# Head pair 2's ranks 0 to 7 lend too: 24 lender slots in pairs, every three slots

**Trace summary.** The page is one execution under the profiler, slowest core; times in us unless marked ns, Lnnn a source line. Parts: engine busy times, 40 slices in busy tenths (PEclk is TensorE's granted clock), DMA queues, the critical chain, the costliest instruction groups (busy, mean ns, idle before and its releaser), DMA issues.

```text
span 372.7 us, 5455 instructions; the slowest of 8 cores (366.9 to 372.7 us)
## 1 busy us (share of the span) xinstructions
PE 278.0 (75%) x2051; PEld 171.9 (46%) x2051; DVE 216.5 (58%) x473; ACT 112.7 (30%) x284; POOL 110.3 (30%) x100
## 2 busy tenths in 40 slices
PE   2978988738879968397388566179978977667776
PEld 1565667425445755375256311033425644343434
DVE  1231459882465149936989999989982212122245
ACT  3130413302223012103044163033546433333423
POOL 1000000791001129202603643243773644342000
PEclk9996989968998999869959966765999999998999
DMA  7999999999999999999998999999999999999992
GB/s 199 320 327 337 339 348 346 343 343 339 316 330 287 311 335 342 345 336 325 310 312 281 317 315 347 334 347 358 282 343 334 339 334 340 339 345 332 320 345 99
DMA packets 18162, 119.65 MB, mean 321 GB/s; under 512 B 2954, under 2 KB 3338, under 8 KB 4062
## 3 DMA queue, kind: packets, MB, share of 16 engines
q0 software_dynamic: 9744, 61.82, 49.5%
q1 hardware_dynamic: 8208, 57.28, 45.9%
q10 hardware_dynamic: 184, 0.20, 0.3%
HBM read 126.42 MB, written 0.26 MB: 340 GB/s over the span
## 4 chain that ended last, share of the span: by engine, by line
DVE 32%; PE 28%; DMA 27%; issue 5%; ACT 3%; another core or an unknown queue 2%; SPq 1%; POOL 0%; DVEq 0%; POOLq 0%
DMA ring<-in_experts,idx 21%; DVE ring L1201 7%; DMA ring<-in_ada_mix 7%; PE ps L1408 4%; DVE found L1123 4%; PE ps L1340 4%; DVE ring L853 4%; PE ps L1396 2%; DVE extra L1201 2%; PE ps L1492 1%; PE ps L1294 1%; PE ps L1461 1%; DVE hot_p L1181 1%; PE ps L1619 1%
## 5 line engine op out<-in xcount | busy, mean ns | idle before, releaser
L604 POOL DMA_INDIRECT ring<-in_experts,idx x44 | 51.8, 1177 | 62.4 <-PE ps L1619 36.1
L1619 PE MATMUL ps<-ring,diag 128*64 128x512 f32 x148 | 44.1, 704 | 22.5 <-ACT diag L785 22.5
L1201 DVE SCALAR_TENSOR_TENSOR ring<-ring,hf_tok 128x1024 f32<-128x1024 f32 x37 | 45.3, 1224 | 23.5 <-DMA ring<-in_experts,idx 21.1
L853 DVE SCALAR_TENSOR_TENSOR ring<-ring,silu_row 128x1024 f32<-128x1024 f32 x24 | 33.8, 1455 | 0.0
L1619 PEld LDWEIGHTS ps<-ring,diag 128*64 128x64 f32 x148 | 9.8, 154 | 48.6 <-ACT diag L785 42.5
L780 ACT ACTIVATE gel<-dot 128x1 f32<-128x1 f32 x48 | 9.7, 201 | 62.8 <-DVE ring L1201 44.3
L768 ACT ACTIVATE u_t<-ps 128x1024 f32<-128x1024 f32 x16 | 16.2, 1024 | 21.7 <-PE ps L1677 21.6
L1340 PE MATMUL ps<-w_kva,x_t 128*128 128x192 f32 x96 | 20.8, 375 | 2.0 <-DVE w_kva L872 2.0
L1619 PE MATMUL ps<-extra,diag 128*64 128x512 f32 x44 | 14.9, 782 | 8.5 <-ACT diag L785 8.1
L1340 PEld LDWEIGHTS ps<-w_kva,x_t 128*128 128x128 f32 x96 | 18.7, 221 | 4.8 <-issue 3.5
L1218 DVE TENSOR_TENSOR pair_diag<-ps,lent_g 128x128 f32<-128x128 f32 x8 | 2.3, 292 | 31.8 <-PE ps L1692 24.4
(11 more groups left out here) (307 smaller groups left out, 507.9 us busy)
## 6 DMA issues: line engine op xcount, KB each, us to landing
ring<-in_ada_rows SPq DMA_DIRECT2D x12, 1024.0 KB, 26.0
ring<-in_ada_mix SPq DMA_DIRECT2D x8, 1024.0 KB, 25.4
ring<-in_w_gate SPq DMA_DIRECT2D x8, 1024.0 KB, 28.3
ring<-in_wq SPq DMA_DIRECT2D x8, 1024.0 KB, 19.1
ring<-in_w_poolx SPq DMA_DIRECT2D x4, 1024.0 KB, 14.1
ring<-in_w_out SPq DMA_DIRECT2D x4, 1024.0 KB, 10.7
x_t<-in_x_t SPq DMA_DIRECT2D x3, 1024.0 KB, 20.3
ring<-in_uqk SPq DMA_DIRECT2D x2, 1024.0 KB, 31.1
```

Source lines behind the costliest of these rows:

```text
L604: g.indirect_dma_start(out=spot(s)[:, :], out_offset=None, in_=a["experts"], in_offset=at, bounds_check=EXPERTS - 1, oob_is_err=False).the ...
L853: ins = v.scalar_tensor_tensor(out=rows[:, n, :], in0=rows[:, n, :], scalar=1.0, in1=silu_row[:, :], op0=ALU.mult, op1=ALU.mult, accum_out ...
L1201: v.scalar_tensor_tensor(out=u, in0=u, scalar=1.0, in1=hf_tok[:, :], op0=ALU.mult, op1=ALU.mult, accum_out=dot[:, s:s + 1]).then_inc(dot_r ...
L1619: ins = mm(ps[half * OWN:(half + 1) * OWN, 2, :], weights, rows[:, half * D // 2:(half + 1) * D // 2], start=(s == SUM_ORDER[0]), stop=(s ...
```

**Starting point.**

| | before |
|---|---|
| time, median of 3 | 373.79 us (373.29 to 375.76) |
| profiled execution, its own time | 374.45 us |
| its span, slowest core (core 2) | 372.7 us (366.9 to 372.7 over the 8 cores) |
| busy: TensorE, VectorE, ScalarE, GpSimd | 278.0, 216.5, 112.7, 110.3 us |
| DMA over the span | 119.65 MB, mean 321 GB/s |
| chain that ended last: VectorE, TensorE, DMA | 32%, 28%, 27% |

**Task.**

```python
def chunk(xc):
    n_tok = xc.shape[0]
    q = (xc @ peer_wq).reshape(n_tok, PEER_HEADS, 2, PEER_HALF)
    s = jnp.einsum('thpc,pnc->thpn', q, peer_keys).astype(jnp.float32)
    s_top, i_top = lax.top_k(s, PEER_TOPK)
    cand = s_top[..., 0, :, None] + s_top[..., 1, None, :]
    cand_idx = i_top[..., 0, :, None] * N_KEYS + i_top[..., 1, None, :]
    best, pos = lax.top_k(cand.reshape(n_tok, PEER_HEADS, PEER_TOPK * PEER_TOPK), PEER_TOPK)
    experts = jnp.take_along_axis(
        cand_idx.reshape(n_tok, PEER_HEADS, PEER_TOPK * PEER_TOPK), pos, axis=-1)
    g = jax.nn.softmax(best, axis=-1).astype(xc.dtype)
    u = peer_u[experts]
    v = peer_v[experts]
    a = jax.nn.gelu(jnp.einsum('thkd,td->thk', u, xc), approximate=False) * g
    return jnp.einsum('thk,thkd->td', a, v)
```

**Change tried.** Ranks 0 to 7 of head pair 2 become lenders as well. The list of lent ids grows from 2048 to 3072, with a column block of 128 kept apart (`ASIDE`, set to -1) and the ids that search it behind; head pair 0 still searches the first 2048 only. There are 24 lender slots in pairs, at every third slot from 25 on, and a single plain slot between two pairs, 11 in all (`ADD_SLOTS`). Such a slot's dot and weight are made as before, but its `v` row is multiplied and added into `added` on VectorE, and TensorE takes `added` in once at slot 61. The one-hot gate products are made for 24 ranks in place of 16, over three banks of PSUM. The order of slots becomes: head pair 0, eight ranks of head pair 2, one of head pair 3, then the pairs with head pair 3 between them, then the last four of head pair 3. Some buffers move (`ranks`, `hot_row`, `hot_r`, `silu_gate`), and the column gain of the last norm comes by one product with a row instead of eight with diagonals.

```diff
@@ -107,35 +107,45 @@
 SQUARES_AT = [1, 2, 4, 5]
 X_PART = [-(-(k + 1) * KEYS // CHUNK) - 1 for k in range(KC)]
 ALONE = 8
-LENDER = 1
+LENDER, MORE = 1, 2
+MORE_RANKS = 8
 LENT = TOPK * P
+ASIDE = P
+MORE_AT = LENT + ASIDE
+TAIL = MORE_AT + MORE_RANKS * P
+RANKS = TOPK + MORE_RANKS
 EXPERTS = NK * NK
 ASKS = {1: 0, 0: TOPK, 2: TOPK + 8, 3: 2 * TOPK + 8}
 NASK = 3 * TOPK + 8
-EARLY_PAIRS = 0
-PAIRS = EARLY_PAIRS + TOPK // 2
-PAIR_AT = [28 + 4 * (n // 2) + n % 2 for n in range(2 * PAIRS)]
-LEND_AT = PAIR_AT[2 * EARLY_PAIRS:]
-_own = iter([(hg, k) for hg in (0, 2, 3) for k in range(TOPK)])
-PLAN = [(LENDER, LEND_AT.index(s)) if s in LEND_AT else next(_own) for s in range(SLOTS)]
+LENT_ASK = {0: LENT, 2: TAIL, 3: TAIL + TOPK}
+LENT_W = TAIL + 2 * TOPK
+PAIRS = RANKS // 2
+PAIR_AT = [25 + 3 * (n // 2) + n % 2 for n in range(RANKS)]
+_own = iter([(hg, k) for hg in (0, 2, 3) for k in range(MORE_RANKS if hg == MORE else 0, TOPK)])
+_lent = iter([(LENDER, k) for k in range(TOPK)] + [(MORE, k) for k in range(MORE_RANKS)])
+PLAN = [next(_lent) if s in PAIR_AT else next(_own) for s in range(SLOTS)]
 IDX_MADE = [0, 2, LENDER, 3]
 GATE_MADE = [0, 2, 3]
-SUM_ORDER = []
+DOT_SLOTS = [_s for _s in range(SLOTS) if _s not in PAIR_AT]
+ADD_SLOTS = [_s for _s in DOT_SLOTS if PAIR_AT[0] < _s < PAIR_AT[-1]]
+TURNED = [_s for _s in DOT_SLOTS if _s not in ADD_SLOTS]
+FREE_ORDER = []
 for _s in range(SLOTS):
     if _s not in PAIR_AT:
-        SUM_ORDER.append(_s)
+        FREE_ORDER.append(_s)
     if _s in PAIR_AT[3::2] or _s == PAIR_AT[-1] + 2:
         _b = PAIR_AT.index(_s) // 2 - 1 if _s in PAIR_AT else PAIRS - 1
-        SUM_ORDER += PAIR_AT[2 * _b:2 * _b + 2]
-DOT_SLOTS = [_s for _s in range(SLOTS) if _s not in PAIR_AT]
-SUM_AT = [SUM_ORDER.index(_s) for _s in range(SLOTS)]
+        FREE_ORDER += PAIR_AT[2 * _b:2 * _b + 2]
+SUM_ORDER = [_s for _s in FREE_ORDER if _s not in ADD_SLOTS]
+SUM_AT = {_s: SUM_ORDER.index(_s) for _s in SUM_ORDER}
 PIECES = 5
-FINAL_ROWS, BORROW_2, ROUTE_3, FRONT_ROWS, LEND, ASK, HOT_ROWS, LATE_ROWS = 2, 3, 6, 7, 10, 11, 14, PAIR_AT[-1] + 3
+FINAL_ROWS, BORROW_2, ROUTE_3, FRONT_ROWS, LEND, ASK, HOT_ROWS, LATE_ROWS = 2, 3, 6, 7, 10, 11, 14, SLOTS - 3
 PARTS = 3
 HOT_N = 16
 HOT_CHUNKS = OWN // HOT_N
 HOT_AT = [14, 15, 18, 22]
-HOT_SUMS = [15, 18, 22, 26]
+HOT_SUMS = [15, 18, 22, 24]
+HOT_BANKS, HOT_W = (0, 1, 3), 6
...
@@ -500,7 +515,11 @@
             if EXTRA <= s < SPOTS:
                 wait_free(eng, NCH + s - EXTRA)
             elif s >= SPOTS:
-                eng.wait_ge(v_used, s - SPOTS + 1)
+                freed = FREE_ORDER[s - SPOTS]
+                if freed in ADD_SLOTS:
+                    eng.wait_ge(add_used, ADD_SLOTS.index(freed) + 1)
+                else:
+                    eng.wait_ge(v_used, SUM_AT[freed] + 1)
...
@@ -779,10 +801,14 @@
                 act.wait_ge(dot_ready, dots + 1)
                 step.link(f(gel[:, s:s + 1], dot[:, s:s + 1], ACT.Gelu))
                 act.wait_ge(gate_ready, GATE_MADE.index(hg) + 1)
+                if s in ADD_SLOTS:
+                    f(weight[:, s:s + 1], gel[:, s:s + 1], ACT.Copy, scale=gate[:, hg, k:k + 1]).then_inc(diag_ready, 1)
+                    return
                 step.link(f(weight[:, s:s + 1], gel[:, s:s + 1], ACT.Copy, scale=gate[:, hg, k:k + 1]))
-                if dots >= 4:
-                    act.wait_ge(v_used, SUM_AT[DOT_SLOTS[dots - 4]] + 1)
-                f(diag[dots % 4][:, :], fold[:, 0:OWN], ACT.Copy, scale=weight[:, s:s + 1]).then_inc(diag_ready, 1)
+                n = TURNED.index(s)
+                if n >= 4:
+                    act.wait_ge(v_used, SUM_AT[TURNED[n - 4]] + 1)
+                f(diag[n % 4][:, :], fold[:, 0:OWN], ACT.Copy, scale=weight[:, s:s + 1]).then_inc(diag_ready, 1)
 
...
@@ -1117,40 +1146,68 @@
 
             def search(hg, n):
...
 
-                dve.wait_ge(lent_ready, 2)
+                dve.wait_ge(lent_ready, 3 if hg in (2, 3) else 2)
                 x = ASKS[hg]
-                for at in range(x, x + n, 8):
-                    step.add(v.max_index(found[:, at:at + 8], lent[:, LENT + at:LENT + at + 8], lent[:, 0:LENT + at + 8]))
+                for at in range(0, n, 8):
+                    if hg == LENDER:
+                        ids, seen = lent_own[:, at:at + 8], LENT
+                    else:
+                        ids, seen = lent[:, LENT_ASK[hg] + at:LENT_ASK[hg] + at + 8], LENT_ASK[hg] + at + 8
+                    step.add(v.max_index(found[:, x + at:x + at + 8], ids, lent[:, 0:seen]))
                 step.sync()
-                return slice(x, x + n), lent[:, LENT + x:LENT + x + n]
+                return x
+
+            def skip(hg, k, x, n, ids):
+
+                cols = slice(hg * TOPK + k, hg * TOPK + k + n)
+                return v.scalar_tensor_tensor(out=idx[:, cols], in0=is_lent[:, x:x + n], scalar=float(EXPERTS), in1=ids,
+                                              op0=ALU.mult, op1=ALU.add)
+
+            def borrowed(hg, k, x, n):
+
+                at, last = slice(x, x + n), LENT if hg == 0 else TAIL
+                step.add(v.tensor_scalar(not_lent[:, at], found[:, at], float(last), None, ALU.is_ge))
+                step.link(v.tensor_scalar(is_lent[:, at], found[:, at], float(last), None, ALU.is_lt))
+                y = LENT_ASK[hg] + x - ASKS[hg]
+                skip(hg, k, x, n, lent[:, y:y + n]).then_inc(idx_ready, 1)
+
+            def repeated(hg, n, ids, at):
+
+                x = ASKS[hg]
...
+                step.link(v.tensor_tensor(is_lent[:, x:x + n], found[:, x:x + n], place[:, at:at + n], ALU.not_equal))
+                return skip(hg, 0, x, n, ids)
 
             def borrow(hg, n):
 
-                at, ids = search(hg, n)
-                step.add(v.tensor_scalar(not_lent[:, at], found[:, at], float(LENT), None, ALU.is_ge))
-                step.link(v.tensor_scalar(is_lent[:, at], found[:, at], float(LENT), None, ALU.is_lt))
-                cols = slice((hg + 1) * TOPK - n, (hg + 1) * TOPK)
-                v.scalar_tensor_tensor(out=idx[:, cols], in0=is_lent[:, at], scalar=float(EXPERTS), in1=ids,
-                                       op0=ALU.mult, op1=ALU.add).then_inc(idx_ready, 1)
+                x = search(hg, n)
+                borrowed(hg, TOPK - n, x, n)
+                if hg == 0:
+                    dve.wait_ge(idx_ready, 2)
+                    step.link(v.memset(lent[:, LENT:LENT + n], -1.0))
 
             def lend():
 
-                dve.wait_ge(pool_made, 4)
-                at, ids = search(LENDER, TOPK)
-                step.link(v.tensor_tensor(is_lent[:, at], found[:, at], place[:, :], ALU.not_equal))
-                v.scalar_tensor_tensor(out=idx[:, LENDER * TOPK:(LENDER + 1) * TOPK], in0=is_lent[:, at], scalar=float(EXPERTS),
-                                       in1=ids, op0=ALU.mult, op1=ALU.add).then_inc(idx_ready, 1)
+                search(LENDER, TOPK)
+                repeated(LENDER, TOPK, lent_own[:, :], 0).then_inc(idx_ready, 1)
+
+            def lend_more():
+
+                x = search(MORE, TOPK)
+                step.link(repeated(MORE, MORE_RANKS, lent[:, TAIL:TAIL + MORE_RANKS], TOPK))
+                borrowed(MORE, MORE_RANKS, x + MORE_RANKS, TOPK - MORE_RANKS)
 
             def keep_own(hg, n):
 
                 x = ASKS[hg]
-                own = slice(TOPK - n, TOPK)
                 gate_norm(hg)
-                dve.wait_ge(pool_made, 4)
...
@@ -1205,17 +1262,21 @@
 
                 dve.wait_ge(gel_turned, b + 1)
                 gel_t = ps[:, 3, P:2 * P].rearrange("p (a t) -> p a t", a=2)
-                if b < EARLY_PAIRS:
-                    for n in range(2):
-                        hg, k = PLAN[PAIR_AT[2 * b + n]]
-                        dve.wait_ge(gate_ready, GATE_MADE.index(hg) + 1)
-                        v.scalar_tensor_tensor(out=pair_diag[:, n, :], in0=gel_t[:, n, :], scalar=gate[:, hg, k:k + 1],
-                                               in1=fold[:, 0:OWN], op0=ALU.mult, op1=ALU.mult).then_inc(pair_ready, 1)
-                    return
-                if b == EARLY_PAIRS:
-                    dve.wait_ge(lent_g_ready, 2 * HOT_CHUNKS)
-                r = 2 * (b - EARLY_PAIRS)
-                v.tensor_tensor(pair_diag[:, :, :], gel_t, lent_g[:, r:r + 2, :], ALU.mult).then_inc(pair_ready, 2)
+                if b == 0:
+                    dve.wait_ge(lent_g_ready, len(HOT_BANKS) * HOT_CHUNKS)
+                v.tensor_tensor(pair_diag[:, :, :], gel_t, lent_g[:, 2 * b:2 * b + 2, :], ALU.mult).then_inc(pair_ready, 2)
+
+            def add_rows(s):
+
+                n = ADD_SLOTS.index(s)
+                rows = spot(s)[:, D:2 * D]
+                dve.wait_ge(diag_ready, DOT_SLOTS.index(s) + 1)
+                if n:
+                    dve.wait_ge(add_used, n)
+                    v.scalar_tensor_tensor(out=added[:, :], in0=rows, scalar=weight[:, s:s + 1], in1=added[:, :],
```

(104 more changed lines are left out.)

51 lines of the change are left out of this document (28 added, 23 removed).

**Forecast.** From about 200 us it took full DMA gathers and VectorE's routing, which holds back their spots, as competing bounds. Traffic saved, -6.5 us, plus idle DMA, 5.5 us, gave -1.0 us: 372.8 us, range 368.5 to 377.5.

**After the run.** Run time went up by 1.9%.

On the chip of the first comparison the changed kernel took 379.48 us (median of 4, 378.68 to 383.94) against 373.54 us (371.75 to 375.76): 1.9% slower, ratio 1.019 with an interval of 1.0101 to 1.028. In some executions, of either kernel, the cores of one half of the chip ran some per cent slower; the ratios, and the mean spans over several executions, leave such executions out, the medians do not. The profiled execution of the changed kernel took 383.94 us, the longest of the four; its cores spanned 365.8 to 382.2 us, mean 373.7, against 366.9 to 372.7, mean 369.9, before.

The account below looks back on a forecast made before the run.

Parts of the forecast that it names:

- The traffic saved: Gathers in the software queue: 224 more asking-lending pairs save about 263 rows, 2.15 MB, 6.5 us at 329 GB/s.
- The added VectorE time: VectorE ahead of the first pair: searches 5 us, one-hot rows 1.4 us, gate sums 2.3 us, together 8.7 us.
- no slack in the backlog of transfers: At 260 to 270 us the backlog has just run out, as VectorE's routing holds back spots; DMA share 0.88 and 0.97.
- 5.5 us of it as idle DMA: Of 8.7 us added on VectorE, about 6.5 falls before slot 14; 5.5 us expected as idle DMA.
- discount on VectorE's lateness: Ahead of the first pair, 8.7 us of added VectorE work was counted as only 5.5 us of idle DMA.
- The slot that now needs head pair 3's ids: Slot 24 was said to wait now for head pair 3's ids; no size given.
- rows saved early: In the slower case, rows saved early only lengthen the idle time, leaving 4.5 us saved.
- the sums added on VectorE: Later in the kernel, the sums added on VectorE were said to fit in its idle time; no cost was counted.
- The strongest way to the other side: Slower: all 8.7 us of routing shows against 4.5 us saved, 378 us; slower by over 1% had chance 0.21.

Follow-up runs that it names:

- the adds later: The changed kernel with the VectorE add of each single plain slot moved behind the pair weights: 387.07 us in the first set, 386.15 us in the second.

**Why the prediction was wrong.**

It forecast 372.8 us, no change, with a range to 377.5; the time was 379.5, against 373.5 before. The spans of the eight cores grew by 3.8 us in the mean, and the slowest core's time by 5.9.

**The main cause.** The change puts 8.0 us more on VectorE ahead of the first pair of lender slots, in a stretch where VectorE is the busiest engine and the DMA queue has nothing to spare, and the queue runs dry: DMA idle time between 240 and 280 us went from a mean of 0.55 to 8.0 us over the cores, 7.5 us more where the traffic saved was worth 6.4. Two runs on a second chip show that VectorE's work is the larger part of this. Taken back: with eight dots shortened, 8.0 us less on VectorE ahead of the first pair and every byte the same, the idle time fell from 6.6 to 2.0 us and the mean span from 375.9 to 370.8 us. Added alone: 5.3 us of extra searching in the kernel before, with nothing lent or moved, made that kernel 1.16% slower (interval 0.34 to 1.98%), 4.4 us.

**The traffic saved** was put at 2.15 MB and 6.5 us, from the rows saved for each pair of asking and lending rank. It was 2.1 MB (62.09 to 59.99 MB in the software queue, mean over cores), 6.4 us at 329 GB/s. As traffic this step held. As time it came only in part even where the idle time was nearly gone: with the short dots transfers alone would put the kernel 5.0 us below the one before (6.4, less 1.4 us more of idle time), and its mean span was 1.4 us below (371.2 against 372.6 us on the second chip). A longer end, below, takes 1.9 us of the difference; 1.7 us stay open.

**The added VectorE time** was put at 8.7 us; it was 8.0. The mechanism, no slack in the backlog of transfers at this point, was named rightly too.

**The first step that failed** is the term "5.5 us of it as idle DMA". It was 7.5 us in the mean (8.0 less 0.55) and 9.8 us on core 1, which was the slowest in the profiled execution. Its discount on VectorE's lateness is not what was wrong: 5.3 us added gave 3.0 us of idle time, and 8.0 us taken back saved 4.6, 0.57 us for each us either way. By that rate VectorE accounts for some 4.6 us of the 7.5 (an estimate from these two runs). What makes up the rest is not shown; two candidates were named without a price, or left out. The slot that now needs head pair 3's ids, slot 24, was said to wait for them; GpSimd stood 8.9 us for it on core 1, and issued one transfer between 233.0 and 248.5 us. With all pairs one slot earlier it went out 5.6 us sooner and the idle time was 5.7 against 6.6 us, as the next slot then waited 9.8 us for a spot. That kernel's mean span was 373.6 against 376.7 us, over two executions of each that were not taken side by side, so the order of the slots may be worth up to 3 us. And rows saved early make the queue shorter, so that it is empty sooner; that is argued, no run takes it alone.

**The second step that failed** is that the sum has no term for the end, and lets the sums added on VectorE fit in idle time at no cost. From the start of the last slot's dot to the end of the span the mean over the cores was 9.8 us before and 12.0 us after. In the kernel before, all that follows the last gathers follows at once; in the changed one TensorE was still behind at the last slots, with the product that takes in the added rows (0.86 us) in its queue too, so that on core 1 the last slot's sum began 5.5 us after its dot where it was 2.2. In the mean, the saved traffic, the idle time and the longer end give -6.4 + 7.5 + 2.2 = 3.3 us of the 3.8 us measured. How TensorE fell behind: on core 1 the first pair's rows were turned at 281.0 against 272.4 us, and on cores 0 to 3 each pair then took some 7.35 us where three slots of gathers take some 8.1 us (an estimate: 57.9 MB over 64 slots at 334 GB/s), so TensorE made up under 1 us a pair. How much of the 2.2 us is the product and how much the lateness is not shown. On core 1 a lower clock came on top: the granted share was 0.67 at 260 to 280 us against 0.81 before, and 0.50 of it (1.2 GHz) from 255 to 265 us, where before it was 0.50 from 250 to 255 us; TensorE had been busy for 11.73 of the 20 us from 240 us where it was 17.78 before. The Trainium skill (TensorE: Matmul & The Clock Gate, Part 1) says that a monitor sets the clock by how busy the array has lately been; the trace agrees in direction. No run takes the clock alone, so its share is argued, not shown.

**The strongest way to the other side** was "all 8.7 us of routing shows against 4.5 us saved", 378 us, with a chance of 0.21 for slower by over 1%. It came within 1.5 us, but in part by luck: the saving was 6.4 us, VectorE's added time showed as idle time at little over half its length, and the end, which it did not name, made up the rest. Its direction was right, and the rows for it (VectorE busy 9.06 of 10 us, the DMA share falling right behind) were there.

**The adds on VectorE**, said to fit in its idle time, cost nothing where they stand: each stood in the chain from pair to pair, but moving them out of it (on core 3 from 7.35 to 5.6 us a pair) gave nothing (mean span 376.3 against 375.9 us), since the pairs then waited for transfers. With these sums put back on TensorE the kernel was 8.4% slower than the one before.

**What to carry to other kernels.**

Saving bytes pays only while the transfers are what one waits for. If the saving is bought with work on the engine whose progress frees the buffers, price that work wherever the queue's share already dips behind it; here each us of it cost some 0.6 us of idle transfers. When slots are reordered, look up when the index of each is made: an in-order issuer stops at the first one that is late. Look at what is still to be done once the last transfer has landed, and which engine is behind there; here that cost 2.2 us which no byte saved could win back. And a chain that fills the list of waits after a stall is not yet the cause; here shortening it changed nothing.

**What was not expected of the hardware.**

- The sums of 11 single slots moved to TensorE, 1.08 us each, should cost 12 us at most, but cost some twice that (409.6 us against 384.4 us for the changed kernel on that chip). On four cores each also brought a wait of 1.15 us for ScalarE in TensorE's in-order queue, and a pair took 7.87 us; on the other four, which set the time, it took some 10 to 11 us, and no run shows why.
- In the changed kernel the same instructions gave a period of 6.0 us a pair on four cores and of some 7.35 us on the other four, whichever half of the chip that was. The whole difference lies between the products of the lender rows and the gelu that reads them (1.77 against 3.12 us), at the full granted clock (1.00 at 300 to 360 us on core 3, which had the long period, as on core 7, which had the short one). Its cause stays open.
- One and the same kernel on one chip, the adds later, took 389.2 us in the profiled execution of one set and 379.8 us in that of the next, with mean spans of 378.7 and 376.3 us. To read a difference of a few us one needs kernels of one set, and beside the time of the slowest core the mean over the cores or the idle time by stretch.
